# Seams between stages split in halves, weights packed in the order of use, and transposes and weight splits moved within the mixer

**Profile.** How to read it: one execution, slowest core, us unless ns; L and a number is a source line. 1 busy time by engine, 2 the same in 40 slices (tenths; PEclk the granted TensorE clock), 3 DMA queues, 4 the chain that set the end, 5 groups by cost and what they waited for, 6 DMA issues and landing times.

```text
span 1656.6 us, 22661 instructions
## 1 busy us (share of the span) xinstructions
PE 1614.6 (97%) x7565; PEld 1335.8 (81%) x7565; DVE 1265.9 (76%) x1240; ACT 1059.9 (64%) x1102; POOL 34.7 (2%) x58
## 2 busy tenths in 40 slices
PE   7999999999999999999999999999999999999997
PEld 6878878887887887888888888888888888888885
DVE  5555764555564486888888898988988888888886
ACT  5565654343556645776776776776776776776775
POOL 0000000000000004200000000000000000000000
PEclk9999999999999998999999999999999999999999
DMA  9533455555453353999999999999999999999993
GB/s 342 181 140 123 145 191 183 198 177 194 161 174 131 115 178 107 354 367 352 349 367 342 349 367 341 351 367 340 351 367 341 349 367 342 352 367 341 343 366 137
DMA packets 331401, 455.99 MB, mean 275 GB/s; under 512 B 15152, under 2 KB 267312, under 8 KB 331360
## 3 DMA queue, kind: packets, MB, share of 16 engines
q1 hardware_dynamic: 330720, 453.14, 80.1%
q0 software_dynamic: 640, 2.30, 0.4%
HBM read 454.34 MB, written 1.05 MB: 275 GB/s over the span
## 4 chain that ended last, share of the span: by engine, by line
PE 92%; DVE 3%; ACT 3%; issue 1%; DMA 0%; DVEq 0%; SPq 0%; ACTq 0%
PE bank L510 28%; PE bank L512 28%; PE bank L511 28%; PE bank L708 2%; PE bank L611 1%; PE bank L795 1%; PE bank L794 1%; ACT w_hi L866 1%; PE bank L589 1%; PE bank L540 1%; DVE w_lo L1154 1%; DVE work L1176 0%; PE bank L559 0%; DVE xs L1262 0%; PE bank L599 0%
## 5 line engine op out<-in xcount | busy, mean ns | idle before, releaser
L1154 DVE TENSOR_TENSOR w_lo<-raw_ring,w_hi 128x2048 fp32r<-128x2048 f32 x429 | 982.5, 2292 | 268.5 <-ACT w_hi L866 259.8
L866 ACT CAST w_hi<-raw_ring 128x2048 fp32r<-128x2048 f32 x429 | 819.6, 1912 | 155.4 <-PE bank L512 153.7
L510 PE MATMUL bank<-w_hi,xg_hi 128*128 128x512 f32 x896 | 360.7, 403 | 0.0
L512 PE MATMUL bank<-w_hi,xg_lo 128*128 128x512 f32 x896 | 351.6, 392 | 0.0
L511 PE MATMUL bank<-w_lo,xg_hi 128*128 128x512 f32 x896 | 350.0, 391 | 0.0
L510 PE MATMUL bank<-w_hi,t_hi 128*128 128x512 f32 x656 | 263.6, 402 | 1.7 <-DVE gates L1258 1.4
L511 PE MATMUL bank<-w_lo,t_hi 128*128 128x512 f32 x656 | 256.4, 391 | 0.0
L512 PE MATMUL bank<-w_hi,t_lo 128*128 128x512 f32 x656 | 256.4, 391 | 0.0
L510 PE MATMUL bank<-w_hi,aT_hi 128*128 128x512 f32 x536 | 210.0, 392 | 2.3 <-DVE aT_lo L1320 2.3
L512 PE MATMUL bank<-w_hi,aT_lo 128*128 128x512 f32 x536 | 208.8, 390 | 0.0
L511 PE MATMUL bank<-w_lo,aT_hi 128*128 128x512 f32 x536 | 208.6, 389 | 0.0
(11 more groups left out here) (165 smaller groups left out, 1024.1 us busy)
## 6 DMA issues: line engine op xcount, KB each, us to landing
raw_ring<-in_w_moe_gate SPq DMA_DIRECT2D x224, 512.0 KB, 5.3
raw_ring<-in_w_moe_up SPq DMA_DIRECT2D x224, 512.0 KB, 6.5
raw_ring<-in_w_moe_down SPq DMA_DIRECT2D x224, 512.0 KB, 5.9
raw_ring<-in_w_in SPq DMA_DIRECT2D x88, 512.0 KB, 4.5
raw_ring<-in_w_ff_gate SPq DMA_DIRECT2D x22, 512.0 KB, 3.7
raw_ring<-in_w_ff_up SPq DMA_DIRECT2D x22, 512.0 KB, 4.7
raw_ring<-in_w_ff_down SPq DMA_DIRECT2D x22, 512.0 KB, 3.9
raw_ring<-in_w_br SPq DMA_DIRECT2D x16, 512.0 KB, 4.3
```

The source lines that it names most:

```text
L510: pe.matmul(to, l_hi, r_hi, start=first, stop=False)
L512: return pe.matmul(to, l_lo, r_hi, start=False, stop=last)
L866: act.copy(w_hi[:, u % SPLIT, :], raw_ring[:, u % RAW, :]).then_inc(s_hi, 1)
L1154: dve.tensor_tensor(w_lo[:, s, :], raw_ring[:, u % RAW, :], w_hi[:, s, :].bitcast(F32), ALU.subtract).then_inc(s_lo, 1)
```

**Old kernel.**

| | before |
|---|---|
| median of 3 runs | 1656.74 us (1655.71 to 1658.39) |
| profiled execution, time / span | 1658.48 us / 1656.6 us |
| mean granted TensorE clock | 0.992 |
| PE busy | 1614.6 us, 97% |
| VectorE (DVE) / ScalarE (ACT) busy | 1265.9 / 1059.9 us |
| DMA packets, bytes | 331401, 455.99 MB, mean 275 GB/s |

**Computes.**

```python
for layer in range(2):
    h = rms_norm(x, norm_mix[layer])
    proj = h @ w_in[layer]                 # 1024 x 5632: q/k/v of branches A, B, C, then 3 gates
    qa, ka, ... = rope(heads(...))         # 6/2, 4/4 and 6/6 heads of 64
    y_a = sliding_window_sink_attention(qa, ka, va, sinks) @ w_br_a[layer]
    y_b = moba_attention(qb, kb, vb) @ w_br_b[layer]
    y_c = dilated_attention(qc, kc, vc) @ w_br_c[layer]
    g = sigmoid(gate_logits)
    x = x + (g[0] * y_a + g[1] * y_b + g[2] * y_c) @ w_out[layer]
    h = rms_norm(x, norm_ffn[layer])
    if layer == 0: x = x + swiglu(h, 1024 -> 2816 -> 1024)
    else:          x = x + moe_swiglu(h, top 2 of 8 experts, 1024 -> 3584 -> 1024)
return rms_norm(x, norm_final)
```

**Change tried.**

- The host packs the weights: `w_dense[u]` and `w_moe[e, u]` are whole units in the order of use, and each unit is one transfer instead of two. The ring's semaphores count 16 a unit instead of 32.
- For three of the four layer norms the gain comes as a column (`gain_col`); the raw stream is transposed and the gain is applied where ScalarE and VectorE take `t_hi` and `t_lo` out of PSUM. The norm before the expert layer keeps the old way.
- The halves of the transposes at the seams are placed inside the products of the unit before and of the first unit after.
- The q/k transposes stand after units 8, 10, 12 instead of 9, 11, 13.
- In the attention slots the split of a weight unit stands between the steps' parts, on ScalarE and VectorE, instead of at the slot's end.
- The second half of the attention output's transposes stands after the first half of the first branch unit.
- Products that reuse a gate bank wait for the multiplications (`s_gated`), not for the merged sum.
- The cosine table holds 32 columns instead of 64.

```diff
-QKT_SLOT = {9: (0, 2), 11: (2, 4), 13: (4, 7)}
+QKT_SLOT = {8: (0, 2), 10: (2, 4), 12: (4, 7)}
...
-                for k, (to, src) in enumerate(parts(raw_ring[:, slot, :])):
-                    if k == 0 and turn_value is not None:
-                        sp.wait_ge(s_lo, turn_value)
-                    sp.dma_start(to, src).then_inc(s_raw[slot], 16)
+                if turn_value is not None:
+                    sp.wait_ge(s_lo, turn_value)
+                sp.dma_start(raw_ring[:, slot, :], src).then_inc(s_raw[slot], 16)
...
+            def transpose_stream(n, half):
+                if n == 0:
+                    pe.wait_ge(s_x[half], 16)
+                elif n < 3:
+                    pe.wait_ge(s_xs, xs_before(n) - 2 + 2 * half)
+                else:
+                    pe.wait_ge(s_xg, 2 * half + 2)
+                transpose_act(norm_call(n), half, xs if n < 3 else h_tok)
...
-                        if (l, j, t, k) == (0, 0, 0, 4):
-                            transpose_stream(0, (1,))
+                        if (j, t, k) == (0, 0, 4):
+                            transpose_stream(2 * l, 1)
...
-                pe.wait_ge(s_o, NSTEP * (l + 1))
-                transpose_act(4 * l + 1, 1, o_tok)
...
                         if j == 0:
+                            if t == 0:
+                                pe.wait_ge(s_o, NSTEP * (l + 1))
+                                transpose_act(4 * l + 1, 1, o_tok)
...
                         if ch and kh == 1:
-                            pe.wait_ge(s_mg, 4 * l + 1 + t)
+                            pe.wait_ge(s_gated, 4 * l + 1 + t)
...
-                for ch in range(2):
-                    square(u + U_OUT + 2 + ch, 1, out_bank[ch])
+                square(u + U_OUT + 2, 1, out_bank[0])
+                def next_stream(t, k):
+                    if (t, k) == (0, 4):
+                        transpose_stream(2 * l + 1, 0)
+                square(u + U_OUT + 3, 1, out_bank[1], next_stream)
...
+            gate_up(n, 0, even, TB, t_hi, t_lo, n + 1)
+            act_transpose(odd, TB, DENSE_G - 1)
+            gate_up(n + 1, 1, even, TB, t_hi, t_lo, n + 2)
+            down(n + 2, odd, TB, acc2, DENSE_G - 1, n + 3, False, False, between=early_transpose)
+            n += 3
+            down(n, even, TB, acc2, DENSE_G, n + 1, False, True, halves=True, between=early_stream)
...
+            def round_stream(n, half):          # ScalarE; split_stream is its like on VectorE
+                call = norm_call(n)
+                for b in (2 * half, 2 * half + 1):
+                    act.wait_ge(s_tr, 4 * call + b + 1)
+                    for k in range(2):
+                        kt = 2 * b + k
+                        last = act.activation(t_hi[:, kt, :], tr_bank(call, b)[:, k * T:(k + 1) * T], ACT.Copy,
+                                              scale=gain_col[:, n, kt:kt + 1])
+                    last.then_inc(s_trh, 1)
...
+                for j in range(ATT_SLOT, 2 * IN_CG):          # ScalarE
+                    for r in (2 * (j - ATT_SLOT), 2 * (j - ATT_SLOT) + 1):
+                        if r < NSTEP:
+                            exponentials(l, r)
+                        if r == NSTEP + 1:
+                            sigmoids(l, 0, (0,))
+                        if r % 2 == 0 and r < NSTEP:
+                            static(u + j - 1 + SPLIT)
+                        if 0 <= r - LAG_PT < NSTEP:
+                            prob_copy(l, r - LAG_PT)
...
+                for j in range(ATT_SLOT, 2 * IN_CG):          # VectorE
+                    for r in (2 * (j - ATT_SLOT), 2 * (j - ATT_SLOT) + 1):
+                        if r < NSTEP:
+                            mask_and_max(l, r)
+                        if 0 <= r - LAG_PT < NSTEP:
+                            reciprocals(l, r - LAG_PT)
+                        if r % 2 == 1 and r < NSTEP:
+                            static(u + j - 1 + SPLIT)
+                        if 0 <= r - LAG_PV < NSTEP:
+                            outputs(l, r - LAG_PV)
...
-                link(last)
+                last.then_inc(s_gated, 1)
+                dve.wait_ge(s_gated, 4 * l + 2 * ch + t + 1)
```

More of the change, by code:

```diff
@@ L259, in bass_trunk @@
         s_mg = sem("s_mg")
+        s_gated = sem("s_gated")
         s_xs = sem("s_xs")
@@ L412, in _ @@
-            n += 3 * (DENSE_G - 3)
-            static(n, down(wd, DENSE_G - 1))
-            mixer_stream(1)
-            def item_stream(i, e):
[L417 to L433, removed]
+                if turn_value is not None:
+                    sp.wait_ge(s_lo, turn_value)
@@ new lines, in fill @@
+                sp.dma_start(raw_ring[:, slot, :], src).then_inc(s_raw[slot], 16)
+            for u in range(MOE_U0):
+                if u == 4:
+                    for to, src in ((rope[:], c_rope), (mask[:], c_masks),
+                                    (sinks[:].rearrange("p l h -> p (l h)"),
+                                     row(attn_sinks.rearrange("l h -> (l h)"), DEPTH * HEADS["A"])),
+                                    (router[:], w_router[0].rearrange("(k p) e -> p k e", p=P))):
+                        sp.dma_start(to, src).then_inc(s_const, 16)
+                fill(u, u - RAW + 1 if u >= RAW else None, w_dense[u])
+                if u == 0:
+                    load_x(1)
@@ L435, in _ @@
+            def item_stream(i, e):
+                with sp.Fori(0, ITEM_UNITS // RAW) as turn:
+                    for q in range(RAW):
+                        fill(MOE_U0 + q, turn * RAW + moe_unit(i, q - RAW + 1), w_moe[e, turn * RAW + q])
             with sp.Fori(0, N_EXP) as e:
@@ L457, in _ @@
             pool.memset(kT[0:DH, :, :].rearrange("p (s two) t -> p s two t", two=2)[:, :, 1, :], 0.0).then_inc(s_zero, 1)
[L458 to L464, removed]
+            pool.wait_ge(s_o, NSTEP * DEPTH)
+            pool.dma_start(gain, row(gain_ffn, D)).then_inc(s_gain, 16)
+            pool.dma_start(route, c_route).then_inc(s_route, 16)
+            pool.wait_ge(s_xg, 4)
+            pool.dma_start(gain, row(gain_final, D)).then_inc(s_gain, 16)
             E = N_EXP
@@ L690, in mixer, with gate_up @@
                 pe.wait_ge(s_trl, 16 * l + 8 + 4)
-                for ch in range(2):
-                    square(u + U_OUT + 2 + ch, 1, out_bank[ch])
-            def gate_up(u, kh, par, tbs, l_hi, l_lo, ready):
+                square(u + U_OUT + 2, 1, out_bank[0])
[3 more added lines that the diff above has]
+                square(u + U_OUT + 3, 1, out_bank[1], next_stream)
+            def gate_up(u, kh, par, tbs, l_hi, l_lo, ready, between=None):
                 pe.wait_ge(s_lo, ready)
                 for t in range(tbs):
+                    if between is not None and t == 1:
+                        between()
                     for k in range(4):
@@ L710, in act_transpose, with down @@
                 last.then_inc(s_at, 1)
-            def down(u, par, tbs, acc, ready_a, ready, first, last_group, halves=False):
+            def down(u, par, tbs, acc, ready_a, ready, first, last_group, halves=False, between=None):
                 pe.wait_ge(s_atl, ready_a)
@@ L716, in down @@
                     for t in range(tbs):
+                        if between is not None:
+                            between(ch, t)
                         for f in range(2):
@@ L723, in down, with group @@
                 last.then_inc(s_used, 1)
-            def group(u, uval, par, tbs, acc, l_hi, l_lo, done, k, first, parts=None):
-                gate_up(u, 0, par, tbs, l_hi, l_lo, uval + 1)
+            def group(u, uval, par, tbs, acc, l_hi, l_lo, done, k, first, parts=None, between=None):
+                gate_up(u, 0, par, tbs, l_hi, l_lo, uval + 1, between)
                 if parts is not None:
@@ L743, in _, with early_transpose, early_stream @@
             for g in range(3):
-                group(n, n, g % 2, TB, acc2, t_hi, t_lo, g, g, g == 1, (s_trl, 4 * 3 + 4) if g == 0 else None)
+                group(n, n, g % 2, TB, acc2, t_hi, t_lo, g, g, g == 1, (s_trl, 4 * 3 + 4) if g == 0 else None,
+                      (lambda: transpose_stream(1, 1)) if g == 0 else None)
                 n += 3 if g else 2
-            with pe.Fori(0, (DENSE_G - 3) // 2) as pair:
+            with pe.Fori(0, (DENSE_G - 5) // 2) as pair:
                 for q in range(2):
                     group(n + 3 * q, pair * RAW + (n + 3 * q), (3 + q) % 2, TB, acc2, t_hi, t_lo, pair * 2 + (3 + q), 1, False)
-            n += 3 * (DENSE_G - 3)
-            act_transpose((DENSE_G - 1) % 2, TB, DENSE_G)
-            down(n, (DENSE_G - 1) % 2, TB, acc2, DENSE_G, n + 1, False, True, halves=True)
+            n += 3 * (DENSE_G - 5)
+            group(n, n, (DENSE_G - 2) % 2, TB, acc2, t_hi, t_lo, DENSE_G - 2, 1, False)
+            n += 3
+            even, odd = (DENSE_G - 1) % 2, (DENSE_G - 2) % 2
+            def early_transpose(ch, t):
+                if (ch, t) == (1, 0):
```

(170 more changed lines are left out.)

98 lines of the change are left out of this document (43 added, 55 removed).

**Predicted.** TensorE was taken to bound the product stages, busy 200.00 of 200 us between 700 and 900 us. Gains of 15.5 us less 1.5 us gave 1656.7 - 14 = 1642.7 us; predicted 1643 us, range 1637 to 1650 us.

**After the run.** The kernel now needs 1.3% less time.

The changed kernel takes 1634.32 us (median of 4 runs, 1632.51 to 1636.15) beside 1656.22 us (1653.37 to 1658.39) for the kernel before. The ratio is 0.9865 with a 95% interval of 0.9846 to 0.9883: 22 us less, where 14 us were predicted. The profiled execution took 1635.88 us with a span of 1633.9 us and a mean granted clock of 0.995.

A forecast was written before the change was run, and what follows sets the result against it.

The forecast's parts named there:

- the splits inside attention: Weight splits between softmax steps on ScalarE and VectorE can delay a probability copy TensorE needs: 1.5 us taken off.
- the output transposes: End of attention: transposes of its output placed inside the branch projection, to gain 0.7 us.
- The start: Kernel start: transposing the raw stream lets TensorE start when x lands, warming products start earlier: 3 us, an estimate.
- The q/k transposes: Before attention: one unit earlier, a whole unit of products covers the last kT copies: 5.5 of 6.4 us.
- Waiting for the multiplications: Products waiting for the gate products instead of the merged sum: takes most of 1.4 us.
- The one before the dense layer: Seam before the dense layer: the same split as at mixer two's start gives 1.7 us.
- the one before mixer 2: Mixer two's start, 3.1 us idle: transposes inside the down products hide most of it, 3 us.
- The router's seam: Seam before the router: a gain of 0.4 us.
- Packing: Expert stage: one transfer per 1 MB weight unit removes packets, not a wait, so the stage should keep its time.

**Why the kernel gained 22 us and not the 14 that were predicted.**

**The main cause.** The change keeps the softmax chain ahead of the weight splits. With the old order of ScalarE and VectorE in the attention slots put back alone, the changed kernel took 1652.26 instead of 1634.32 us: 17.9 of the 22 us depend on it by the medians, 15.7 by the fastest runs. A split holds VectorE for 2.29 us and ScalarE for 1.91 us; at the slot's end it stood ahead of the next step's masks and exponentials, and the probability copy that TensorE needs came out behind both. TensorE then waited up to 2.2 us for it in the changed kernel with the old order, and up to 0.8 us in the kernel before. But the order does this only together with the parts around it: put alone into the kernel before it saved 3.75 us, since the wait moved to the attention output's transposes. With the whole change the stretch from the first attention slot to the second branch unit fell by 7.5 us in the two mixers. That the place of the output transposes, inside the first branch unit, is the part that was missing is argued from that wait; they were not put back alone.

By stretches the 22.7 us between the profiled spans are 7.5 us of attention, 7.3 of the input units, 6.4 of the seams before the dense layer and before mixer 2, 2.5 of the start and 0.6 of the rest, less 1.7 in the branch and output units.

**Where the prediction failed.** It took 1.5 us off for the splits inside attention, "which can delay a probability copy that TensorE needs", and gave the output transposes 0.7 us: 0.8 us lost in all. The stretch gained 7.5 us, of which 1.2 us are a fall of the granted clock that began behind mixer 2's wait for the kT copies. This one step, of the wrong sign, is 8.3 us, about the whole distance to the measured 22. That the misses of the other terms, below, cancel to within 1 us is luck. The step priced the new place of the split and never the old one. The trace of before had it: the chain of waits there runs from the kT copies through a rounding of 1.91 us and a subtraction of 2.29 us into the next step's maxima, at 100.4 to 104.6 us, and again through both at 108.6 to 112.7 us.

```profile
108.60 1.81 ACT w_hi L866
110.43 2.29 DVE w_lo L1154
...
113.81 1.65 ACT gates L941 x8
```

**The start** was forecast at 3 us and brought 2.48. The gain no longer holds it up: the transposes began at 4.73 instead of 8.52 us. But a table load of ScalarE, 1.28 us, now stands between them and the rounding, as the chain of waits of the changed kernel from 0 to 26 us shows (`ACT L844` at 5.93):

```profile
1.22 3.47 DMA ident<-in_c_ident
4.73 1.13 PE bank L456 x4
5.93 1.28 ACT L844
7.23 0.85 ACT t_hi L844 x2
8.19 1.67 DVE t_lo L1166 x4
9.90 4.79 PE bank L476 x12
```

In the kernel before the same load ran ahead of every wait and cost nothing:

```profile
0.71 1.28 ACT L891 ACT_TABLE_LOAD   x1 [0.71 <-PEq L1557]
```

**The q/k transposes** one unit earlier were forecast at 5.5 us and brought 7.34 in the input units, as the idle 6.4 us went whole, and with them the fall of the granted clock behind the wait in mixer 2, from 501.5 to 504.9 us in the kernel before, of which this stretch held the first 1.1 us. The prediction did not see that this gain needs the slot order: with the splits at the slots' ends, moving the transposes was worth 2.45 us (1654.71 to 1652.26 us), with the new order 9.6 us.

**Waiting for the multiplications** instead of the merged sum was forecast to bring most of 1.4 us. Taken back it cost 1.1 us in the medians, which is inside their intervals, and 0.45 us in the traces. But the stretch that it belongs to, the branch and output units, became 1.66 us longer, so here too the sign was wrong. The shorter attention is not the reason: with the old slot order and the old place of the q/k transposes both put back, attention took 81.39 / 80.83 us and this stretch 36.27 / 36.30 us, as long as in the changed kernel. What made it longer stays open. What TensorE waits for there is VectorE. The timeline of the changed kernel:

```profile
176.45 2.29 DVE L1128 TENSOR_TENSOR w_lo<-raw_ring,w_hi 128x2048 fp32r<-128x2048 f32 x1 [2.25 <-ACT w_hi L814]
...
178.66 1.88 DVE L1233 TENSOR_TENSOR gates<-gates,bank 128x512 f32<-128x512 f32 x3
...
185.15 4.49 DVE L1128 TENSOR_TENSOR w_lo<-raw_ring,w_hi 128x2048 fp32r<-128x2048 f32 x2
186.17 1.04 PE L456 MATMUL bank<-ident,gates 128*128 128x128 f32 x8
...
189.56 1.28 DVE L1156 TENSOR_TENSOR t_lo<-bank,t_hi 128x512 fp32r<-128x512 f32 x2
```

The merge starts behind one subtraction of a weight unit, and the subtraction for the transposed result, ready from 187 us on, behind two more, which hold VectorE from 185.15 to 189.64 us. Moving those two was not tried.

**The seams.** The one before the dense layer was forecast at 1.7 us and brought 2.39, the one before mixer 2 at 3 and brought 4.04. Mixer 2's is more because its old idle time was followed by a fall of the granted clock, from 416.2 to 419.6 us; without the 1.7 us that this cost, the seam gained 2.3. With its early transposes taken back the seam lost 4.34 us again, and the kernel took 1641.87 us.

**The router's seam** was forecast at 0.4 us, and from the last output unit to the second expert the profiled executions took 153.36 and 152.96 us. That these agree is luck. The profiled execution of the kernel before lost 1.7 us more to half clock there, and with the clock taken off the stretch became 1.3 us longer: all six traces with the change in this place give 147.7 to 148.0 us, the two without it 146.5 and 146.7 us. The change was not put back there, but the timelines point to the cause. The transposes of the stream's first half, now inside the last output unit, hold that unit's last products up by 1.09 us, and everything behind waits for the sum that these products end. The last output unit starts at 618.32 us before and at 596.26 us after, and VectorE's multiplication of the second half by the gain comes 6.97 us behind that before and 8.14 us after. The changed kernel:

```profile
599.20 1.09 PE L456 MATMUL bank<-ident,work 128*128 128x128 f32 x8
...
604.40 1.29 DVE L1150 TENSOR_TENSOR work<-xs,qT 128x512 f32<-128x512 f32 x2
...
605.75 1.09 PE L456 MATMUL bank<-ident,work 128*128 128x128 f32 x8 [1.35 <-DVE work L1150]
```

and the kernel before:

```profile
625.29 1.29 DVE L1176 TENSOR_TENSOR work<-xs,qT 128x512 f32<-128x512 f32 x2
...
626.63 1.09 PE L540 MATMUL bank<-ident,work 128*128 128x128 f32 x8 [0.43 <-DVE work L1176]
```

**Packing** the weights changed nothing, as forecast: packets fell from 331401 to 65049, and experts two to eight took 870.31 instead of 870.23 us. The Trainium skill (DMA: Bandwidth & Descriptors, Bandwidth) asks for transfers of 1 MiB or more. The trace is in line with it, since the DMA share between 700 and 900 us fell from 1.06 to 0.91 at the same work of TensorE. TensorE did not wait for transfers, so no time came of it.

**Reading the busy time.** TensorE's idle time fell by 14.3 us (from 42.0 to 27.7) and its busy time by 8.4 us (1614.6 to 1606.2), for the same 7565 matmuls. The second part was invisible in the idle time that the prediction summed up. Half clock is 5.1 us of it, as the time at 0.50 fell from 20.4 to 10.2 us. The other 3.3 us are then waits that the profile counts as busy, by its modelled ends of matmuls: attention lost 3.1 us of listed waits and, without the clock, 6.3 us of time. The Trainium skill (Perfetto Trace Analysis, Identifying the Most-Contended Engine) says that matmul occupancy is not a good measure of how near a kernel is to its limit, since pipelined instructions look smaller in the trace. The numbers here bear out the warning but not that direction: the busy time was too large, not too small. The starts of the n-th products show both parts.

**What to carry to other kernels.**

Price a moved instruction at the place that it leaves as well as at the one that it takes: ask which link of the chain that feeds the bottleneck a 2 us job with slack stands ahead of. Expect moves that shorten neighbouring waits to depend on each other, since one alone only brings the bottleneck sooner to the next wait; run them alone and together before adding them up. At a seam, place the pieces inside products that are already running, not merely in halves; but ahead of the products whose result the next stage waits for, a piece delays that stage by its own length, as before the router. And take the half clock off before reading a small gain from two traces.

**What the runs showed of the hardware.**

A short wait of TensorE can cost about as much again in clock. In the changed kernel with the old slot order, a wait of 1.6 us at the end of attention was followed by 3.4 us at a granted clock of 0.50, which is 1.2 of 2.4 GHz, in both mixers, and the unit in them took 8.10 instead of 6.48 us. It does not follow every wait. With the old place of the q/k transposes put back as well, the same wait of 1.6 us was followed by no fall. In the kernel before, 3.3 us for the kT copies were followed by one in mixer 2 and not in mixer 1, while with both the slot order and the q/k transposes put back mixer 1 had it too. After the router the half clock lasted 3.4, 10.2 or 13.7 us in different executions, and half of the step from 3.4 to 10.2 us, 3.4 us, equals the distance between the changed kernel's two pairs of times, at 1632.6 and 1636.0 us, though only the slower pair has a trace.
